# Sixteen-column products of a hybrid decoder kernel, moved beside its first two projection units

## The chip, the cores and the metric

The kernel runs on all 8 cores of one Trainium2 chip, each with its own engines: TensorE (PE, with PEld for its weight loads), VectorE (DVE), ScalarE (ACT), GpSimd (POOL) and SyncE (SP), which here only issues transfers. The metric is the device time in microseconds of the slowest core.

## The reference

One layer, fp32, 2048 positions of 1024 features:

```python
h = rms_norm(x, norm_pre[l])
proj = jnp.einsum('bld,dn->bln', h, w_in[l])
(gdn_qkv, gdn_z, gdn_b, gdn_a, d_q, d_k, d_v, d_z,
 s_b, s_c, s_x, s_z, merge_logits) = jnp.split(proj, split_at, axis=-1)
...
y_a = gdn_branch(...)        # k, v, q: causal conv of 4 taps, SiLU; beta and g come from gdn_b, gdn_a
y_b = diff_attn_branch(...)
y_c = short_conv_branch(...)
branch_out = jnp.einsum('blkw,kwd->blkd', branches, w_branch[l])
merged = jnp.sum(gates * branch_out, axis=2)
x = x + rms_norm(jnp.einsum('bld,de->ble', merged, w_out[l]), norm_post[l])
```

`gdn_b` and `gdn_a` together are only 8 columns of `w_in` (4 heads each). The change concerns them, and the two projections of 128 columns that run first.

## The kernel before

Every core computes keys and values of all positions and queries, gates and output of its own 256. The first third of the program is a list of "full" units, `FULL` (L64): unit u takes 128 columns of `w_in`, u 0 to 3 and so on, over all positions. A unit is 4 blocks, one for each group `rb` of R = 512 positions; a block is 8 contraction tiles `k` of three fp32r matmuls each (`mm3`, L952 to L954: high by high, high by low, low by high), 24 in all, accumulated in one PSUM bank. Unit 2, `AB`, is the 8-column one: its weights are kept as 16 columns (high and low halves side by side, `w_ab`), so a block of it is 16 matmuls (L979), 64 in the unit.

`BLOCKS` sets the order on PE: for each `rb` the blocks of unit 0 and 1, then all of unit 2, then unit 3 and on. Block n goes to bank n modulo 7, and PE waits until DVE has emptied the block that was there before. After both blocks of a group PE multiplies the summed squares by ones (L993, "the row sum" below) into bank 7; ACT makes the RMS scale of it (`row_scale`: Ln, Exp into `rs_pre` or `rs_own`), and DVE scales the blocks into `raw` (`take_block`), then runs the convolution over a whole unit (`finish_unit`, four passes over 2048 columns); ACT does SiLU and stores.

The input x arrives in 8 pieces of 4 tiles (half a group, 1 MB), into two buffers, `stage[0]` and `stage[1]`; those of the first group are loaded in smaller parts. For each tile ACT writes `xT_hi` (`x_high`), DVE `xT_lo` (`x_low`), and PE waits for `xT_lo` tile by tile in units 0 and 1. The squares `x_sq` of the first piece are made by DVE, the others by ACT; POOL adds them, 7 adds for each group. SP loads piece n when `xT_lo` and the squares of piece n-2 are done (L560 to L562).

Weights alternate between two slots. Slot 0 holds unit 0 in two halves, and its low half is made by DVE for tiles 0 to 3 and by POOL for 4 to 7. Slot 1 (unit 1) is loaded whole after x, ACT copies its high part, DVE makes its low part after the first group's `x_low`. For later units SP loads a slot when PE has finished its unit, ACT makes the high part (`wide_high`), POOL the low part (`wide_low`). ACT takes these in an order written out by hand: the copy for the unit after next stands behind the SiLU of an earlier unit. DVE's order is by hand too: the `take_block` of group rb-1 stand behind both `x_low` of group rb.

Of the kernel before, what the change touches and what calls it, by code (L numbers as in the profile page):

```python
# [21 lines left out]
F32 = mybir.dt.float32  # L22
F32R = mybir.dt.float32r
ALU = mybir.AluOpType
# [41 lines left out]
AB = 2  # L66
FULL.insert(AB, ("ab", 0, COL_B))
WIDE = [u for u in range(len(FULL)) if u != AB]

# [21 lines left out]
FULL_BANKS, BEAT_BANKS = 7, 5  # L91
# [38 lines left out]
def block_bank(n):  # L130
    return n % (FULL_BANKS if BLOCKS[n][0] < AB + 2 else BEAT_BANKS)

# [52 lines left out]
def build(nc, x_pieces, x_own, consts_in, vecs_in, w_full, w_ab_in, w_own, alibi_in, a_log, dt_bias, lam_vecs,  # L185
          norm_post, w_branch, w_out, out):
    with ExitStack() as ctx:
# [244 lines left out]
        wab_split = sem("wab_split")  # L432
# [9 lines left out]
        first_w_ld = (ow_ld[0], wf_ld[0])  # L442
# [10 lines left out]
        kT_ld, cumB_ld = sems("kT_ld", 2), sems("cumB_ld", 2)  # L453
        low_st, ktok_st = sems("low_st", 2), sems("ktok_st", 2)
# [14 lines left out]
        gate_ld = [(s, 0) for s in sems("gate_ld", 2)] + [(s, 16 * TILES // 2) for s in vT_ld]  # L469
# [5 lines left out]
        for u, (kind, _, _) in enumerate(FULL[:BEAT_UNIT]):  # L475
            so_far[slot(u)] += 0 if kind == "ab" else 16
            stored_after.append(so_far[slot(u)])
# [75 lines left out]
        def _(sp):  # L553
# [111 lines left out]
            sp.wait_ge(ss_mm, RB)  # L665
            sp.wait_ge(conv_done, CONVS.index(LAST_SECOND) + 1)
# [159 lines left out]
        def _(pool):  # L826
# [6 lines left out]
            def wide_low(g):  # L833
                pool.wait_ge(wf_hi, g + 2)
# [3 lines left out]
            def own_low(o):  # L838
# [8 lines left out]
            pool.wait_ge(wf_hi, 2)  # L847
            pool.wait_ge(wf_lo, 1)
            ks = slice(KT // 2, KT)
            tt(as_r(full_raw[0])[:, ks, :], full_raw[0][:, ks, :], as_r(full_hi[0])[:, ks, :].bitcast(F32), ALU.subtract  # L850
               ).then_inc(wf_lo, 1)
# [97 lines left out]
        def _(pe):  # L949
# [11 lines left out]
            def full_block(u, rb):  # L961
# [3 lines left out]
                if u == AB:  # L965
                    pe.wait_ge(wab_split, 2)
                else:

                    pe.wait_ge(wf_lo, WIDE.index(u) + (1 if n == 0 else 2))
# [1266 lines left out]
```

## Time and profile before

| | us |
|---|---|
| median of 3 runs | 907.47 (900.1 to 907.52) |
| the profiled execution: span of its slowest core, core 2 | 916.5 |
| spans of its 8 cores | 888.0 to 916.5 |
| busy in core 2: PE, PEld, DVE, ACT, POOL | 840.5, 730.7, 510.9, 353.7, 386.7 |
| share of PE in the chain that ended last | 60% (DMA 19%, DVE 11%) |

No other time of the profiled execution is recorded than its spans, so the span is taken as its own time; it is 9 us above the median. Starts and stretches below count from the start of core 2's span. PE's matmuls are pipelined: the time that one costs is the distance to the next one's start, not its own duration.

### The profile page before, as it was taken

The numbers are of one execution on the slowest core, as the hardware profiler recorded it, in microseconds if no ns is written. First come the engines' busy times: TensorE is split into PE (matmuls) and PEld (weight loads), VectorE is DVE, ScalarE is ACT, GpSimd is POOL, SyncE is SP. The second block draws the span as 40 slices with busy tenths as digits, with TensorE's granted clock in tenths as the row PEclk, the third lists the DMA queues.
The fourth block names the chain that finished last, engine by engine and source line by source line (L and its number), as shares of the span: only waits on it lengthen the run. The fifth ranks groups of instructions, "written<-read, shape, count | busy, mean of one in ns | idle before, by whom it ended". The sixth has DMA issues, their size and how long they took to land.

```text
span 916.5 us, 13716 instructions; the slowest of 8 cores (888.0 to 916.5 us)
## 1 busy us (share of the span) xinstructions
PE 840.5 (92%) x5193; PEld 730.7 (80%) x5193; DVE 510.9 (56%) x938; ACT 353.7 (39%) x671; POOL 386.7 (42%) x227
## 2 busy tenths in 40 slices
PE   3999999999987979989989999999996799999787
PEld 2765888888866857868979999989985699999776
DVE  6987538666211249769543354545515575563793
ACT  5762113111544545300322333324334456655742
POOL 3871111120432424111455666647645386634560
PEclk9999999999989989999989999989997799999999
DMA  7431112116698779451797767656688655817941
GB/s 209 138 115 69 69 69 69 69 70 115 143 179 194 203 203 260 109 168 58 192 259 177 188 183 217 179 138 171 215 192 247 186 134 172 224 42 218 314 152 47
DMA packets 113730, 145.72 MB, mean 159 GB/s; under 512 B 32192, under 2 KB 80512, under 8 KB 110208
## 3 DMA queue, kind: packets, MB, share of 16 engines
q1 hardware_dynamic: 104944, 121.73, 49.3%
q10 hardware_dynamic: 8720, 23.11, 8.8%
q8 instruction: 42, 0.69, 0.3%
q14 instruction: 24, 0.20, 0.1%
HBM read 108.08 MB, written 36.73 MB: 158 GB/s over the span
## 4 chain that ended last, share of the span: by engine, by line
PE 60%; DMA 19%; DVE 11%; SPq 4%; issue 2%; ACT 2%; POOL 1%; DVEq 0%; ACTq 0%
PE bank L952 14%; PE bank L954 13%; PE bank L953 13%; PE bank L958 8%; DMA low_all<-dec 7%; DMA gates<-gate_st 5%; DVE xT_lo L1712 4%; PE bank L1180 2%; DVE inv_prod L1709 2%; PE bank L1215 2%; PE bank L979 2%; DMA stage<-x_pieces 2%; PE bank L1201 2%; DVE s_buf L1712 1%; SPq L653 1%
## 5 line engine op out<-in xcount | busy, mean ns | idle before, releaser
L828 POOL TENSOR_TENSOR w_r<-w_slot,w_r 128x1024 fp32r<-128x1024 f32 (+1 forms) x69 | 179.8, 2606 | 250.0 <-ACT w_r L1311 247.2
L952 PE MATMUL bank<-xT_hi,w_r 128*128 128x512 f32 x512 | 208.6, 407 | 20.9 <-DVE xT_lo L1712 16.1
L953 PE MATMUL bank<-xT_lo,w_r 128*128 128x512 f32 x512 | 203.0, 397 | 0.0
L954 PE MATMUL bank<-xT_hi,w_r 128*128 128x512 f32 x512 | 202.9, 396 | 0.0
L952 PE MATMUL bank<-xo_hi,w_r 128*128 128x256 f32 (+1 forms) x448 | 133.6, 298 | 11.2 <-DVE gate_st L1709 9.3
L1311 ACT ACTIVATE w_r<-w_slot 128x1024 fp32r<-128x1024 f32 (+1 forms) x73 | 74.5, 1040 | 178.0 <-DMA w_slot<-w_full 95.6
L952 PEld LDWEIGHTS bank<-xT_hi,w_r 128*128 128x128 f32 x512 | 98.6, 193 | 47.5 <-DVE xT_lo L1712 12.0
L953 PE MATMUL bank<-xo_lo,w_r 128*128 128x256 f32 (+1 forms) x448 | 129.0, 288 | 0.0
L954 PE MATMUL bank<-xo_hi,w_r 128*128 128x256 f32 (+1 forms) x448 | 128.7, 287 | 0.0
L954 PEld LDWEIGHTS bank<-xT_hi,w_r 128*128 128x128 f32 x512 | 98.3, 192 | 21.2
L953 PEld LDWEIGHTS bank<-xT_lo,w_r 128*128 128x128 f32 x512 | 98.8, 193 | 20.2 <-issue 0.7
L952 PEld LDWEIGHTS bank<-xo_hi,w_r 128*128 128x128 f32 x448 | 87.5, 195 | 13.9 <-issue 10.3
L953 PEld LDWEIGHTS bank<-xo_lo,w_r 128*128 128x128 f32 x448 | 87.7, 196 | 0.6 <-issue 0.2
L954 PEld LDWEIGHTS bank<-xo_hi,w_r 128*128 128x128 f32 x448 | 87.6, 196 | 0.0
L1712 DVE SCALAR_TENSOR_TENSOR stage<-raw,vec,stage 128x2048 f32<-128x2048 f32 x24 | 64.5, 2688 | 0.9
L828 POOL TENSOR_TENSOR raw<-raw,stage 128x512 fp32r<-128x512 f32 x16 | 17.5, 1094 | 92.7 <-ACT stage L1311 92.7
L1709 DVE TENSOR_TENSOR inv_prod<-inv_Tt,inv_L 128x2 f32<-128x2 f32 (+45 forms) x122 | 46.4, 420 | 9.2 <-DMA inv_L<-low_all 9.1
L1709 DVE TENSOR_TENSOR state<-state_d,bank 128x512 f32<-128x512 f32 x15 | 10.3, 688 | 70.4 <-PE bank L958 70.3
L2068 DVE CUSTOM_DVE_ANT_0 s_buf<-bank,alibi 128x512 f32<-128x512 f32 x64 | 40.2, 669 | 16.7 <-PE bank L1180 16.4
L1712 DVE SCALAR_TENSOR_TENSOR xT_lo<-stage,vec,xT_hi 128x512 fp32r<-128x512 f32 x32 | 47.5, 1540 | 2.3 <-ACT xT_hi L1311 2.2
L828 POOL TENSOR_TENSOR pairM<-low,consts 128x512 f32<-128x512 f32 x16 | 20.8, 1302 | 65.9 <-DMA ktok<-ktok_all 65.9
L828 POOL TENSOR_TENSOR wb_lo<-wb_raw,wb_hi 128x512 fp32r<-128x512 f32 x24 | 36.9, 1570 | 21.8 <-ACT wb_hi L1311 21.8
(213 smaller groups left out, 1490.9 us busy)
## 6 DMA issues: line engine op xcount, KB each, us to landing
w_slot<-w_own SPq DMA_DIRECT2D x56, 512.0 KB, 4.7
kv_saved<-stage ACTq DMA_DIRECT2D x8, 1024.0 KB, 4.0
k_in<-k_parts SPq DMA_DIRECT2D x8, 1024.0 KB, 14.0
w_slot<-w_full SPq DMA_DIRECT2D x15, 512.0 KB, 4.6
stage<-x_pieces SPq DMA_DIRECT2D x6, 1024.0 KB, 5.9
wb_raw<-w_branch SPq DMA_DIRECT2D x24, 256.0 KB, 6.4
kT<-kv_saved SPq DMA_DIRECT2D x16, 256.0 KB, 5.8
dec<-cum_rows SPq DMA_DIRECT2D x16, 256.0 KB, 5.7
```

What stands on the lines that cost most here:

```text
L828: return pool.tensor_tensor(out_, a, b, op)
L952: pe.matmul(dst, lhs[0], rhs[0], start=first, stop=False)
L953: pe.matmul(dst, lhs[0], rhs[1], start=False, stop=False)
L954: return pe.matmul(dst, lhs[1], rhs[0], start=False, stop=last)
L958: last = pe.matmul(dst[:, h * P:(h + 1) * P], lhs[:, h, :], rhs[:, h, :], start=True, stop=True)
L979: last = pe.matmul(dst[0:4 * H, :], w_ab[:, k, :], x[:, k, cols], start=start, stop=stop)
L1180: last = pe.matmul(bank[n % SCORE_BANKS][:, 0:w], q_in[:, h, m, part, t * P:(t + 1) * P].bitcast(F32R), k_in[h % 2][:, m, g * R:g * R + w] ...
L1201: last = pe.transpose(dst[:, k * P:(k + 1) * P], s_buf[j % 2][:, 0, at:at + P], ident)
L1311: return act.activation(out_, in_, func, **kw)
L1709: return dve.tensor_tensor(out_, a, b, op)
L1712: return dve.scalar_tensor_tensor(out_, a, s, b, op0, op1)
L2068: dve.tensor_tensor_reduce(s_buf[p][:, m, g * R:g * R + w], bank[n % SCORE_BANKS][:, 0:w], alibi[:, t, g * R:g * R + w], 1.0, -3e38, ALU.a ...
```

## The change

The 16-column unit leaves `FULL`. Its products are issued as four blocks beside units 0 and 1, into banks 3 to 6: in group 0 after both blocks, in groups 1 and 2 between unit 0's and unit 1's block, in group 3 after both. Units 0 and 1 keep three banks among them. The first block of both units is interleaved by contraction tile. For that both units' weights are loaded, copied and subtracted in halves (ACT's copies in `x_high`, DVE's subtractions in `x_low`), all low halves on DVE; ACT makes the first piece's squares; the split of `w_ab` stands before group 1. The scaled results of the small blocks go to `x_sq` after `take_block` of group 3 (`take_ab`, behind all adds and all four small blocks). SP's wait for the last odd unit's convolution stands at the third `load_gram` in place of before the first.

```diff
-AB = 2
-FULL.insert(AB, ("ab", 0, COL_B))
-WIDE = [u for u in range(len(FULL)) if u != AB]
+AB = 1
+WIDE = list(range(len(FULL)))
...
-FULL_BANKS, BEAT_BANKS = 7, 5
+EARLY_BANKS, BEAT_BANKS = 3, 5
+AB_BANK = 3
...
 def block_bank(n):
-    return n % (FULL_BANKS if BLOCKS[n][0] < AB + 2 else BEAT_BANKS)
+    if n < 2 * RB:
+        return n % EARLY_BANKS
+    if n < 3 * RB:
+        return (2, 0, 1, 3)[n - 2 * RB]
+    return (n - 2 * RB) % BEAT_BANKS
...
-            load_first_w(0)
+            load_first_w(0, 0)
             load_first_x(0, 1)
+            load_first_w(1, 0)
             load_first_x(1, 2)
             load_first_x(2, 4)
-            load_first_w(1)
+            load_first_w(0, 1)
+            load_first_w(1, 1)
             load_first_x(4, 6)
             load_first_x(6, 8)
-            load_wide(1)
...
+            def first_blocks():
+                for k in range(KT):
+                    pe.wait_ge(x_lo_done, k + 1)
+                    for u in range(2):
+                        pe.wait_ge(wf_lo, 2 * (k // (KT // 2)) + u + 1)
+                        last = mm3(bank[u][:, :], (as_r(full_hi[u])[:, k, :], as_r(full_raw[u])[:, k, :]),
+                                   (xT_hi[:, k, 0:R], xT_lo[:, k, 0:R]), k == 0, k == KT - 1)
...
+            def ab_block(rb):
+                pe.wait_ge(ab_step, 2)
+                for k in range(KT):
+                    for x, start, stop in ((xT_hi, k == 0, False), (xT_lo, False, k == KT - 1)):
+                        last = pe.matmul(bank[AB_BANK + rb][0:4 * H, :], w_ab[:, k, :], x[:, k, rb * R:(rb + 1) * R],
+                                         start=start, stop=stop)
+                last.then_inc(ab_step, 1)
+
             for rb in range(RB):
-                full_block(0, rb)
-                full_block(1, rb)
+                if rb == 0:
+                    first_blocks()
+                    ab_block(0)
+                elif rb < RB - 1:
+                    full_block(0, rb)
+                    ab_block(rb)
+                    full_block(1, rb)
+                else:
+                    full_block(0, rb)
+                    full_block(1, rb)
+                    ab_block(rb)
...
+                    if k == 1 and rb == 0:
+                        first_high(1, 0)
                     if k == KT // 2 and rb == 0:
-                        first_high(1)
+                        first_high(0, 1)
+                        first_high(1, 1)
                     f(xT_hi[:, k, rb * R:(rb + 1) * R], x[:, kk, :], ACT.Copy, scale=vec[:, VEC_PRE + k:VEC_PRE + k + 1]
                       ).then_inc(x_hi_done, 1)
+                    if k and rb == 0:
+                        x_square((k - 1) // (KT // 2), (k - 1) % (KT // 2))
...
-                    if n == 0:
-                        tt(x_sq[:, kk, :], x[:, kk, :], x[:, kk, :], ALU.mult).then_inc(sq_ready, 1)
+                    if n == 0 and kk == 0:
+                        first_low(1, 0)
+                if n == 0:
+                    first_low(0, 1)
+                    first_low(1, 1)
...
             x_low(0)
             x_low(1)
-            tt(as_r(full_raw[1])[:, :, :], full_raw[1][:, :, :], as_r(full_hi[1])[:, :, :].bitcast(F32), ALU.subtract
-               ).then_inc(wf_lo, 1)
+            dve.wait_ge(small_ld, 80)
+            dve.wait_ge(ab_step, 1)
+            tt(w_ab[:, :, 2 * H:4 * H], w_ab_raw[:, :, :], w_ab[:, :, 0:2 * H].bitcast(F32), ALU.subtract
+               ).then_inc(ab_step, 1)
...
             for u in range(2):
                 take_block(u, RB - 1)
+            for rb in range(RB):
+                take_ab(rb)
             for u in range(2):
                 finish_unit(u)
```

On PE, in group 1, the rows of the changed order around the place between unit 0's and unit 1's block (the weights `w_r2`, `w_r0` are unit 0's high and low, `w_r3`, `w_r1` unit 1's; `w_ab` has 16 columns):

```order
L956 MATMUL bank2<-xT_hi_99,w_r0_85 128x512
L994 MATMUL bank4<-xT_hi_99,w_ab_72 16x512
L994 MATMUL bank4<-xT_lo_100,w_ab_72 16x512
...
L954 MATMUL bank0<-xT_hi_99,w_r3_88 128x512
L955 MATMUL bank0<-xT_lo_100,w_r3_88 128x512
L956 MATMUL bank0<-xT_hi_99,w_r1_86 128x512
```

The 16 small matmuls of bank 4 stand here. Before, unit 1's first matmul followed unit 0's last one, and all 64 small matmuls stood after the fourth row sum.

On ACT, the rows before that follow the table load at the start of the program:

```order
L1311 ACTIVATE w_r2_87<-w_slot0_75 128x512
L1311 ACTIVATE xT_hi_99<-stage0_96,vec_50 128x512 x4
L1311 ACTIVATE w_r2_87<-w_slot0_75 128x512
L1311 ACTIVATE xT_hi_99<-stage1_97,vec_50 128x512 x4
L1311 ACTIVATE w_r3_88<-w_slot1_76 128x1024
L1311 ACTIVATE x_sq_82<-stage1_97 128x512 x4
```

The same place of the change:

```order
L1332 ACTIVATE xT_hi_99<-stage0_96,vec_50 128x512
L1332 ACTIVATE w_r3_88<-w_slot1_76 128x512
L1332 ACTIVATE xT_hi_99<-stage0_96,vec_50 128x512
L1332 ACTIVATE x_sq_82<-stage0_96 128x512
...
L1332 ACTIVATE x_sq_82<-stage0_96 128x512
L1332 ACTIVATE w_r2_87<-w_slot0_75 128x512
L1332 ACTIVATE w_r3_88<-w_slot1_76 128x512
L1332 ACTIVATE xT_hi_99<-stage1_97,vec_50 128x512
L1332 ACTIVATE x_sq_82<-stage0_96 128x512
```

The fourth square of the first piece, on which the load of group 1's first piece waits, now stands behind both second weight halves and the fifth `xT_hi`.

On DVE, the same start, before:

```order
L1709 TENSOR_TENSOR w_r0_85<-w_slot0_75,w_r2_87 128x512
L1712 SCALAR_TENSOR_TENSOR xT_lo_100<-stage0_96,vec_50,xT_hi_99 128x512
L1709 TENSOR_TENSOR x_sq_82<-stage0_96 128x512
...
L1712 SCALAR_TENSOR_TENSOR xT_lo_100<-stage1_97,vec_50,xT_hi_99 128x512 x4
L1709 TENSOR_TENSOR w_r1_86<-w_slot1_76,w_r3_88 128x1024
```

And in the change:

```order
L1735 TENSOR_TENSOR w_r0_85<-w_slot0_75,w_r2_87 128x512
L1738 SCALAR_TENSOR_TENSOR xT_lo_100<-stage0_96,vec_50,xT_hi_99 128x512
L1735 TENSOR_TENSOR w_r1_86<-w_slot1_76,w_r3_88 128x512
L1738 SCALAR_TENSOR_TENSOR xT_lo_100<-stage0_96,vec_50,xT_hi_99 128x512 x3
L1735 TENSOR_TENSOR w_r0_85<-w_slot0_75,w_r2_87 128x512
L1735 TENSOR_TENSOR w_r1_86<-w_slot1_76,w_r3_88 128x512
L1738 SCALAR_TENSOR_TENSOR xT_lo_100<-stage1_97,vec_50,xT_hi_99 128x512 x4
L1735 TENSOR_TENSOR w_ab_72<-w_ab_raw_73,w_ab_72 128x8x8
```

Four squares left DVE, and two weight halves now stand ahead of the second piece's `xT_lo`.

## Rows read from the trace of the kernel before

**Rows 1.** Chain that ended last, first 112 us: start us, us, what.
```profile
50.53 9.72 DVE xT_lo L1712 x6
...
72.82 14.83 PE bank L979 x64
```

**Rows 2.** Busy time by stretch, core 2; columns in the first line.
```profile
core 2: us, PE busy (x) PEld busy (x) DVE busy (x) ACT busy (x) POOL busy (x), PEclk, DMA share, GB/s
9.30:23.50 14.20, 9.09 (x24) 4.86 (x24) 13.48 (x13) 9.55 (x15) 9.13 (x6) 1.00 0.76 243
...
64.00:72.80 8.80, 8.80 (x30) 6.67 (x31) 1.58 (x8) 0.20 (x1) 1.03 (x1) 0.81 0.17 61
```

**Rows 3.** Timeline, DVE: start us, us, engine line op out<-in xcount.
```profile
8.46 0.75 DVE L1712 SCALAR_TENSOR_TENSOR xT_lo<-stage,vec,xT_hi 128x512 fp32r<-128x512 f32 x1 [1.55 <-ACT xT_hi L1311]
...
9.12 0.68 DVE L1709 TENSOR_TENSOR x_sq<-stage 128x512 f32<-128x512 f32 x1
...
14.42 6.86 DVE L1712 SCALAR_TENSOR_TENSOR xT_lo<-stage,vec,xT_hi 128x512 fp32r<-128x512 f32 x4
...
21.20 2.30 DVE L1709 TENSOR_TENSOR w_r<-w_slot,w_r 128x1024 fp32r<-128x1024 f32 x1
23.42 13.67 DVE L1712 SCALAR_TENSOR_TENSOR xT_lo<-stage,vec,xT_hi 128x512 fp32r<-128x512 f32 x8
```

**Rows 4.** Timeline, SP's issues and ACT; in brackets idle us before, and its end.
```profile
9.02 0.74 SPq L587 DMA_DIRECT2D w_ab_raw<-w_ab  x1
...
9.74 0.72 ACT L1311 ACTIVATE xT_hi<-stage,vec 128x512 fp32r<-128x512 f32 x1 [1.40 <-DMA stage<-x_pieces]
...
13.09 0.63 ACT L1311 ACTIVATE w_r<-w_slot 128x512 fp32r<-128x512 f32 x1 [0.62 <-DMA stage<-x_pieces]
...
14.59 7.20 SPq L562 DMA_DIRECT2D stage<-x_pieces  x2
...
22.46 2.56 ACT L1311 ACTIVATE xT_hi<-stage,vec 128x512 fp32r<-128x512 f32 x4 [1.07 <-DMA stage<-x_pieces]
...
34.41 0.63 ACT L1311 ACTIVATE rs_pre<-rs_pre 128x512 f32<-128x512 f32 x1
```

**Rows 5.** Timeline, PE: a row sum and the next matmul, then two slow matmuls.
```profile
43.39 1.02 PE L993 MATMUL bank<-x_acc,consts 128*128 128x512 f32 x2
43.85 0.79 PE L952 MATMUL bank<-xT_hi,w_r 128*128 128x512 f32 x1
...
64.82 0.63 PE L952 MATMUL bank<-xT_hi,w_r 128*128 128x512 f32 x1
65.25 0.63 PE L953 MATMUL bank<-xT_lo,w_r 128*128 128x512 f32 x1
```

**Rows 6.** The same chain: unit 3's first matmul, and the transposes behind its 96.
```profile
87.65 0.23 PE bank L952
...
109.43 1.11 PE bank L1003 x16
```

**Rows 7.** Timeline, DVE, ACT and POOL after the fourth group.
```profile
74.31 1.29 DVE L1709 TENSOR_TENSOR raw<-bank,rs_own 128x512 f32<-128x512 f32 x2 [8.73 <-ACT rs_own L1311]
...
75.24 2.41 POOL L828 TENSOR_TENSOR w_r<-w_slot,w_r 128x1024 fp32r<-128x1024 f32 x1 [10.20 <-ACT w_r L1311]
...
85.80 1.28 DVE L1761 TENSOR_SCALAR stage<-raw,vec 128x2048 f32<-128x2048 f32 x1
...
94.28 1.92 ACT L1311 ACTIVATE stage<-stage 128x2048 f32<-128x2048 f32 x1 [6.44 <-DVE stage L1712]
...
94.54 1.87 DVE L1709 TENSOR_TENSOR raw<-bank,rs_pre 16x512 f32<-16x512 f32 x3
```

**Rows 8.** Timeline, ACT: unit 5's weights after unit 3 has ended.
```profile
113.53 1.06 ACT L1311 ACTIVATE w_r<-w_slot 128x1024 fp32r<-128x1024 f32 x1 [15.80 <-DMA w_slot<-w_full]
```

**Rows 9.** DMA issues, first 100 us: count, KB each, median us to landing.
```profile
stage<-x_pieces SPq DMA_DIRECT2D x6, 1024.0 KB, 5.9
...
w_ab_raw<-w_ab SPq DMA_DIRECT2D x1, 32.0 KB, 10.9
```

More of the change, by code:

```diff
@@ L474, in build @@
         stored_after, so_far = [], [0, 0]
-        for u, (kind, _, _) in enumerate(FULL[:BEAT_UNIT]):
-            so_far[slot(u)] += 0 if kind == "ab" else 16
+        for u in range(BEAT_UNIT):
+            so_far[slot(u)] += 16
             stored_after.append(so_far[slot(u)])
@@ L973, in full_block @@
                         pe.wait_ge(x_lo_done, KT * rb + k + 1)
-                    if n == 0 and k == KT // 2:
-                        pe.wait_ge(wf_lo, 2)
-                    if u == AB:
-                        for x, start, stop in ((xT_hi, k == 0, False), (xT_lo, False, k == KT - 1)):
-                            last = pe.matmul(dst[0:4 * H, :], w_ab[:, k, :], x[:, k, cols], start=start, stop=stop)
-                    else:
-                        g = WIDE.index(u)
-                        last = mm3(dst[:, :], (as_r(full_hi[g % 2])[:, k, :], as_r(full_raw[g % 2])[:, k, :]),
-                                   (xT_hi[:, k, cols], xT_lo[:, k, cols]), k == 0, k == KT - 1)
@@ L984, in full_block @@
-                last.then_inc(block_mm, 1)
-            for rb in range(RB):
-                full_block(0, rb)
-                full_block(1, rb)
+                    last = mm3(dst[:, :], (as_r(full_hi[u % 2])[:, k, :], as_r(full_raw[u % 2])[:, k, :]),
+                               (xT_hi[:, k, cols], xT_lo[:, k, cols]), k == 0, k == KT - 1)
+                last.then_inc(block_mm, 1)
+            def first_blocks():
[5 more added lines that the diff above has]
+                                   (xT_hi[:, k, 0:R], xT_lo[:, k, 0:R]), k == 0, k == KT - 1)
+                        if k == KT - 1:
+                            last.then_inc(block_mm, 1)
@@ L998, in _ @@
                 if u == AB + 1:
-                    pe.wait_ge(evac, UNIT_END[AB])
+                    pe.wait_ge(ab_step, 2 + 2 * RB)
                     pe.wait_ge(rs_ln, RB)
                     for c in range(TILES):
-                        at = GDN_CONV - 1 + c * P
-                        last = pe.transpose(bank[7][:, 4 * H * c:4 * H * (c + 1)], raw[slot(AB)][0:4 * H, at:at + P],
+                        rb, at = c // (R // P), c % (R // P) * P
+                        last = pe.transpose(bank[7][:, 4 * H * c:4 * H * (c + 1)], x_sq[0:4 * H, rb, at:at + P],
                                             ident[0:4 * H, 0:4 * H])
@@ L1382, in _ @@
             x_high(1)
-            wide_high(1)
-            x_squares(1)
+            x_square(1, KT // 2 - 1)
+            act.wait_ge(small_ld, 80)
+            f(w_ab[:, :, 0:2 * H], w_ab_raw[:, :, :], ACT.Copy).then_inc(ab_step, 1)
             for rb in range(1, RB):
@@ L1388, in _ @@
                 row_scale(rb - 1)
-            act.wait_ge(small_ld, 80)
-            f(w_ab[:, :, 0:2 * H], w_ab_raw[:, :, :], ACT.Copy).then_inc(wab_split, 1)
             act.wait_ge(lam_step, 2)
             f(lam_s[:, 2:4], lam_s[:, 0:2], ACT.Exp).then_inc(lam_step, 1)
+            wide_high(2)
             row_scale(RB - 1)
-            wide_high(2)
             def full_unit(u):
@@ L1441, in _ @@
                 full_unit(u)
-                if u + 3 in WIDE and 3 <= WIDE.index(u + 3) <= WIDE.index(BEAT_UNIT + 1):
-                    wide_high(WIDE.index(u + 3))
+                if u + 3 <= BEAT_UNIT + 1:
+                    wide_high(u + 3)
                 if u == AB + 1:
```

78 lines of the change are left out of this document (36 added, 42 removed).

## The prediction

> **What bounds the kernel now.** I read the chain of waits first. In its first 73 us PE is not the link: the chain stands on DVE's `xT_lo`, as in the piece at 50.53, most of the time [rows 1]; then it passes to PE, and the 64 small matmuls are one unbroken link of 14.83 us. The stretches say the same: until 64 us DVE is almost without a gap while PE issues 24 matmuls in 14.2 us, and when PE comes free of it, the granted clock is 0.81 for 8.8 us [rows 2]. So there is an early stage in which PE has idle time, and behind it work of 14.8 us that needs nothing but x and `w_ab`. From 87.65 us, when unit 3 starts, to 240 us PE shows no wait worth a row; what is gained at 87.65 is gained at 240. The question is how much of the 14.8 us the idle time can take, and whether the start-up is hurt.
>
> **Prices.** A small matmul costs 14.83/64 = 0.232 us [rows 1], a block of 16 of them 3.71. A unit's 96 matmuls take 109.43 - 87.65 = 21.78 us [rows 6], so a block of 24 costs 5.45. A row sum costs 43.85 - 43.39 = 0.46 [rows 5]. At the low clock a matmul costs 65.25 - 64.82 = 0.43 in place of 0.227 [rows 5], the 1.2 GHz level in place of 2.4. One `xT_lo` takes 0.75 us while POOL is idle, 6.86/4 = 1.72 while POOL adds squares [rows 3].
>
> **Step 1, the first group.** DVE loses four squares (4 x 0.68) and the whole low part of unit 1 (2.30), and gains three weight halves (0.69 alone by the 0.68 of a like operation, 2.30/2 = 1.15 beside POOL) and the 0.2 us split of `w_ab` [rows 3]. That is about 1.8 us less work, but it comes in another order. At 243 GB/s [rows 2] each 256 KB of weights put ahead of x costs 1.07 us: tile 1 comes at 10.8 in place of 9.74, tile 4 at 13.09 + 2.1 = 15.2 [rows 4]. ACT then has two weight halves (0.63 each) and one `xT_hi` (0.64) before DVE can go on with tile 4, at 17.1. DVE meanwhile makes its two low halves, 16.3 to 18.6, beside POOL, and then four `xT_lo` at 1.72: 25.5. With the `w_ab` split it starts group 1 at 25.7, not at 23.4 [rows 3]: 2.3 us late. `w_ab` itself lands 10.9 us after its issue at 9.0 [rows 4, 9], at 19.9, before ACT and DVE come to it at 22 and 25. The load of group 1's first piece hangs on the fourth square, issued at 14.59 before [rows 4], and this square moves to 17.7 by the same list; with 5.9 us to land [rows 9], up to the 7.9 of before (14.59 to 22.46 [rows 4]), the piece is there at 23.6 to 25.6, just covered. The bounds for this step are 0 (the savings on DVE show in full) and 4 us (a late piece adds to it).
>
> PE gains nothing lasting here. The interleaved first blocks follow `xT_lo` (six matmuls, 1.4 us, for each 1.7), and end at 27; the small block and the row sum bring it to 31, and from then on it again follows `xT_lo` through unit 0's block of group 1.
>
> **Step 2, where PE takes over.** Group 1's last `xT_lo` ends at 37.1 before (23.42 + 13.67 [rows 3]), and at 39.4 now. From there PE has without a break: three matmuls 0.7, five blocks 27.2, three small blocks 11.1, three row sums 1.4: 40.4 us, up to 79.8. Is it really without a break? Group 2's `xT_lo` ends near 53 and group 3's near 66 (63.9 before plus 2.3), while PE comes to the last tile of group 3 only near 70; so DVE, the bound before, is no longer late. Three banks: unit 1's block of group rb takes the bank that DVE empties right after `x_low` of the group, for which the scale is ready early (35.0 for group 0 [rows 4]); the small block of 3.71 us lies between, so it hides the 0.67 us. I cost the banks at 0. If the small block weren't there, up to 0.7 us each time would show.
>
> After the thin stretch before 39.4 the clock may be low, as it was at 64.8 for nine matmuls, 9 x 0.2 = 1.8 us [rows 5]. Other stretches without long waits kept it. Bounds 0 and 1.8; I take 1.0. Unit 3 (now unit 2) then starts at 80.8 where it started at 87.65: **6.8 us earlier**. Of the 14.83 us, 3.71 stay in the open by construction (the fourth small block), 2.3 go to the later start, and the rest is idle time that PE didn't have.
>
> **Step 3, the weights behind it.** The small unit was also cover. Unit 2's weights can be loaded only when unit 0's last block ends. By the row of a later unit, ACT's copy starts 113.53 - 109.4 = 4.1 us after that [rows 8]; 1.06 for it and 2.41 on POOL [rows 7, 8] make 7.6. PE has 5.45 + 3.71 + 0.46 = 9.6 us of work: covered, with 2 to spare. Unit 3's weights hang on a longer row: scale 1.3, two evacuations 1.29, four small ones 2.5 (1.87/3 each), convolution 8.5 (85.80 to 94.28), SiLU 1.92, copy 1.06, POOL 2.41 [rows 7, 8]: 19 us against the 21.8 us of unit 2 on PE. Covered too, with 2.8 to spare; before, the small unit gave 14.8 more. The moved wait of SP for the last odd convolution I cost at 0: it frees the first `kT` load alone, and the trace shows no wait for that one.
>
> **The sum.** 87.65 - 80.8 = 6.8 us; with step 1 and the clock at their ends 10.1 and 4.3. The later stages wait for transfers that their own steps issue, on every core alike, so I let the shift through. Against the profiled execution that is 916.5 to 909.7. The median is 9 us lower, by its cores' later stages, not by this one: 907.5 - 6.8 = **901 us**.
>
> **Rivals.**
> - *Clean start*, chance 0.17: the savings on DVE offset the later x, and no clock is lost. For it: DVE does have less work. Against: ACT's order puts four operations between tile 3 and tile 4. 907.5 - 10.1 = 897.
> - *Clock*, 0.12: in the profile three matmuls at a time with waits up to 1.2 us between them ran at the high level from 13.3 us on, but after such a stretch the low one was granted [rows 2, 5]. If the now longer thin start holds the low level, 48 matmuls by 0.2 us of delay and a late small block push PE's take-over 4 us out: gain 3, 904.5. [...]
> - *Given back*, 0.13: cores differ by more than this in the later, transfer-bound stages, and a shift of 7 us is taken up by a wait there. 907.
> - *Three banks*, 0.08, the slower side: unit 1's block waits for DVE to empty its bank, and this stands behind both `x_low` and the scale of the group before, which itself stands behind ACT's squares. It decides from the point where the evacuation comes more than 3.71 us after unit 0's block. For it: DVE and ACT are now chained to PE in every group. Against: the scale was ready at 35.0, 2 us before `x_low` ended [rows 4]. If each of three groups lost a block's 5.45 us, the gain of 6.8 would be a loss of 9.5: 917.
> - The forecast itself, 0.50.
>
> **Range and chances.** The executions shown spread by 7 us, so a shift below 1% (9 us) is what a measurement of this kernel can't tell from no change. The range goes from 891 (a gain of 9, between the forecast and the clean start, from the fastest execution, 900.1) to 908 (given back), which leaves out the banks and the far low end. Faster by over 1%: most of the clean start, and a third of the forecast by that spread: 0.32. Slower by over 1%: the banks, 0.08. Within: 0.60.
>
> **What would show it.** On PE no run of 64 small matmuls, but four of 3.7 us; unit 2 starts near 81 us; between 40 and 80 us PE has no wait and the clock is 1.00. DVE's group 1 starts near 25.7. PE waits for `w_r` from POOL neither before unit 2 nor before unit 3. The forecast is wrong if PE waits for `raw` from DVE in groups 1 to 3, if `xT_lo` of group 1 ends after 41, or if the kernel after 240 us takes longer than before.

## The result and the profile after

The kernel before took 907.74 us in the median of 20 executions and the changed kernel 898.55 us, also of 20. Eight of these last 20 fell in a slower state, in which cores of one die show a lower granted clock; the ratio leaves such executions out, and the other twelve have a median of 893.2 us. The ratio is 0.9867, with a 95% interval of 0.9832 to 0.9901: 9 to 15 us less, where I had said 6.8. A second series on another chip gave 0.989 (0.9854 to 0.9926). The metric is the slowest of 8 cores, and which core that is depends on the late, transfer-bound stages. The mean span of four cores moves less: from 894.9 to 887.3 us on cores 0 to 3 of that second series (each +-0.5; here and below +- is one standard error) and from 894.3 to 888.4 on cores 4 to 7 (+-0.6 and +-0.9). So 6 to 8 us are common to all cores.

Milestones of the profiled executions, means over the 8 cores, in us from each core's start:

| | before | changed | less |
|---|---|---|---|
| transposes of the small results (unit 3's end, now unit 2's) | 108.4 | 100.2 | 8.2 |
| first `kT` of the Gram stage used | 235.4 | 227.3 | 8.1 |
| last `kT` used | 354.4 | 344.2 | 10.2 |
| last tile of the wide units begun | 435.0 | 426.6 | 8.4 |
| first scores of the attention | 682.7 | 673.9 | 8.8 |

The 8.2 us are there at the transposes and are carried through. What the ratio shows beyond them (9 to 15 us) I can't put down to a step; it stays open. Core 2 of the profiled execution before was an outlier (916.5), so its span against 894.9 after is no measure of it. One profiled execution fixes such a milestone only to about 1.5 us: the changed kernel has its transposes at 100.2 and at 100.5 us, and `sp_wait_back` below, which has the same program up to there, at 101.8.

The changed kernel by stretch, core 7, the slowest (the columns are in the first line); this answers to [rows 2]:

```profile
core 7: us, PE busy (x) PEld busy (x) DVE busy (x) ACT busy (x) POOL busy (x), PEclk, DMA share, GB/s
9.30:23.50 14.20, 10.91 (x30) 7.59 (x30) 10.12 (x8) 10.27 (x19) 7.71 (x6) 1.00 0.78 242
23.50:40.00 16.50, 16.36 (x67) 10.21 (x67) 13.76 (x15) 12.11 (x21) 11.45 (x8) 1.00 0.45 149
40.00:64.00 24.00, 24.00 (x104) 16.83 (x102) 24.00 (x18) 18.20 (x32) 19.74 (x13) 1.00 0.31 118
64.00:72.80 8.80, 8.80 (x39) 7.12 (x38) 1.88 (x8) 1.52 (x3) 2.58 (x2) 1.00 0.16 58
```

From 23.5 us PE is filled: 104 matmuls in the 24 us to 64. The 1.00 of the first row holds for its end alone: up to 19.5 us the matmuls stand 0.43 us apart. Between 64 and 72.8 us, where the granted clock had been 0.81, it is 1.00. Before, PE of core 2 had waited for `xT_lo` three times from 60 to 64 us, 0.7 to 0.8 us each, and then ran at the low level for some 3.5 us; so did cores 0 and 6, the other five not.

The chain that ended last, first 80 us, core 7 (start, us, what), in place of [rows 1]:

```profile
15.50 1.32 DVE xT_lo L1738
16.82 3.40 DVE w_r L1735 x2
20.21 2.07 DVE xT_lo L1738 x2
22.28 1.25 issue
23.53 3.48 DVE xT_lo L1738 x2
27.06 0.50 PE bank L954
...
28.72 3.69 PE bank L994 x16
32.42 0.86 PE bank L1014 x2
...
38.76 3.72 PE bank L994 x16
...
54.30 3.72 PE bank L994 x16
...
75.28 3.72 PE bank L994 x16
79.00 0.86 PE bank L1014 x2
```

The chain passes from DVE's `xT_lo` to PE at 27.06 us and never goes back. The 64 small matmuls (L994) are four pieces of 3.7 us, and unit 2 starts behind the row sum at 79.9 us (predicted 80.8). I had PE take over at 39.4 us. PE's waits say the same for this core, from 8 to 110 us; all of them end by 22 us:

```profile
PE bank L954 <- DVE xT_lo L1738: 9.7, 2, 9.1
PE bank L954 <- DVE w_r L1735: 2.7, 1, 2.7
```

(In us in total, times, longest; 9.1 is the wait for the very first tile.) Before, the same view of core 2:

```profile
PE bank L952 <- DVE xT_lo L1712: 16.1, 10, 9.4
PE bank L952 <- DVE w_r L1709: 1.3, 1, 1.3
```

Why group 1 was quicker shows in DVE and POOL of core 7 (start, us, ..., in brackets idle time before; the eight `xT_lo` of group 1 begin at 27.07):

```profile
27.07 5.86 DVE L1738 SCALAR_TENSOR_TENSOR xT_lo<-stage,vec,xT_hi 128x512 fp32r<-128x512 f32 x4
33.18 2.74 DVE L1738 SCALAR_TENSOR_TENSOR xT_lo<-stage,vec,xT_hi 128x512 fp32r<-128x512 f32 x4 [0.25 <-ACT xT_hi L1332]
```
```profile
29.11 3.26 POOL L835 TENSOR_TENSOR x_acc<-x_acc,x_sq 128x512 f32<-128x512 f32 x2
35.59 6.06 POOL L835 TENSOR_TENSOR x_acc<-x_acc,x_sq 128x512 f32<-128x512 f32 x4 [3.21 <-ACT x_sq L1332]
```

The last four take 0.69 us each, while POOL stands idle for 3.21 us; beside POOL one takes 1.7. Group 1 needs 8.8 us and ends at 35.9. Over the 8 cores it starts at 24.2 to 27.1 us (predicted 25.7), takes 8.5 to 11.6 us (predicted 13.67) and ends at 34.2 to 35.9 (predicted 39.4). Where it takes the full 11.6 us, on core 1, PE does catch up with it and waits twice, 0.73 us each; on core 3 (10.6 us) once, 0.71. Before, POOL came to group 1 with its additions of group 0 unfinished and was never idle in it; core 2:

```profile
28.17 1.56 POOL L828 TENSOR_TENSOR x_acc<-x_sq 128x512 f32<-128x512 f32 x1
29.87 10.23 POOL L828 TENSOR_TENSOR x_acc<-x_acc,x_sq 128x512 f32<-128x512 f32 x6
```

In the changed kernel POOL has lost unit 0's half weights, is early by that, and waits for ACT's squares: on core 7 1.07, 3.21 and 0.47 us. The squares are later too, for the second piece of group 1 lands later: at 27.9 to 32.4 us over the 8 cores, at 26.1 to 28.5 before.

**An account of the 8.2 us.** Up to the transposes PE has, at the high clock, 288 matmuls of three wide units at 0.227 us, 64 small ones at 0.232 and four row sums at 0.86: 83.6 us, the same in both kernels. (The 0.86 holds the slower matmul behind each row sum, so these four aren't counted as matmuls at the low clock.) Means over the cores: before, the first matmul starts at 9.0 us and 17.5 matmuls run at the low clock, 0.2 us more each, 3.5 us; 108.4 - 9.0 - 3.5 - 83.6 leaves 12.3 us of stalls. Changed: 9.3 us, 13.5 matmuls or 2.7 us, and 100.2 - 9.3 - 2.7 - 83.6 leaves 4.6 us of stalls. So 7.7 us of the gain are stalls that are gone, 0.8 is clock, and the first matmul gives back 0.3.

### The profile page after: what moved, and what is told of

It reads as the page before. It is cut to its first block, busy times and chain, and to the rows that moved or that the text cites. A ratio compares the mean times of both kernels' runs of the same rounds, so it can differ in the third digit from the quotient of the medians.

```text
span 894.9 us, 13718 instructions; the slowest of 8 cores (877.4 to 894.9 us)
## 1 busy us (share of the span) xinstructions
PE 829.0 (93%) x5193; PEld 722.8 (81%) x5193; DVE 505.1 (56%) x936; ACT 355.5 (40%) x676; POOL 380.7 (43%) x226
## 4 chain that ended last, share of the span: by engine, by line
PE 72%; DMA 14%; DVE 6%; SPq 3%; issue 2%; ACT 2%; POOL 1%; DVEq 0%; ACTq 0%
PE bank L954 17%; PE bank L956 16%; PE bank L955 16%; PE bank L960 10%; DMA kT<-kv_saved 5%; DMA gates<-gate_st 4%; PE bank L1236 2%; PE bank L1201 2%; PE bank L1222 2%; PE bank L994 2%; DVE s_buf L1738 1%; PE bank L1156 1%; DMA stage<-x_pieces 1%; PE bank L1180 1%; DMA wb_raw<-w_branch 1%
## 5 line engine op out<-in xcount | busy, mean ns | idle before, releaser
L835 POOL TENSOR_TENSOR w_r<-w_slot,w_r 128x1024 fp32r<-128x1024 f32 x68 | 175.5, 2581 | 223.7 <-ACT w_r L1332 220.9
L954 PEld LDWEIGHTS bank<-xT_hi,w_r 128*128 128x128 f32 x512 | 97.7, 191 | 38.7 <-DVE xT_lo L1738 11.6
L1738 DVE SCALAR_TENSOR_TENSOR stage<-raw,vec,stage 128x2048 f32<-128x2048 f32 x24 | 66.7, 2777 | 0.9
L1735 DVE TENSOR_TENSOR state<-state_d,bank 128x512 f32<-128x512 f32 x15 | 10.3, 687 | 69.9 <-PE bank L960 69.9
L2100 DVE CUSTOM_DVE_ANT_0 s_buf<-bank,alibi 128x512 f32<-128x512 f32 x64 | 40.1, 669 | 13.6 <-PE bank L1201 13.3
L1738 DVE SCALAR_TENSOR_TENSOR xT_lo<-stage,vec,xT_hi 128x512 fp32r<-128x512 f32 x32 | 42.6, 1385 | 2.9 <-ACT xT_hi L1332 2.9
## 6 DMA issues: line engine op xcount, KB each, us to landing
k_in<-k_parts SPq DMA_DIRECT2D x8, 1024.0 KB, 15.7
```

What stands on the lines that cost most here:

```text
L835: return pool.tensor_tensor(out_, a, b, op)
L954: pe.matmul(dst, lhs[0], rhs[0], start=first, stop=False)
L1735: return dve.tensor_tensor(out_, a, b, op)
L1738: return dve.scalar_tensor_tensor(out_, a, s, b, op0, op1)
L2100: dve.tensor_tensor_reduce(s_buf[p][:, m, g * R:g * R + w], bank[n % SCORE_BANKS][:, 0:w], alibi[:, t, g * R:g * R + w], 1.0, -3e38, ALU.a ...
```

## The experiments

On the chip of the first four, cores 4 to 7 had a mean granted clock of 0.95 or less in every execution of every kernel, the one before included, and cores 0 to 3 one near 0.975 in most. So these four are read on cores 0 to 3: the time of the transposes, and the mean span (before 894.4 +-0.8). The changed kernel wasn't run on that chip; its transposes on cores 0 to 3 stand at 100.15 and 100.06 us in the two profiled executions that there are, against 108.8 before: 8.7 us. By the slowest core, mostly one of cores 4 to 7, the medians are 918.3, 915.3, 918.4 and 924.4 us for `small_late`, `old_start`, `small0_twice` and `small_twice`, and 918.0 before; no ratio is on record for them.

### The interleaved start without the early small blocks (`small_late`)

```diff
 for rb in range(RB):
     if rb == 0:
         first_blocks()
-        ab_block(0)
-    elif rb < RB - 1: full_block(0, rb); ab_block(rb); full_block(1, rb)
     else:
         full_block(0, rb); full_block(1, rb)
-        ab_block(rb)
     ... row sum ...
+for rb in range(RB): ab_block(rb)
```
DVE takes the small results after `finish_unit` of units 0 and 1.

> The changed kernel with all four small blocks put back behind the fourth row sum (and their scaling behind the first two convolutions), the interleaved start kept. Theory A (PE has no wait from the end of group 0, 27 us, so the place of the small blocks is nearly the whole gain): the transposes behind the first later unit start near 108 us, as before, and the time is within 3 us of before (ratio 0.997 to 1.003). Theory B (the interleaved start brings a part of its own): transposes at 105 or earlier, 3 to 5 us faster than before (ratio near 0.995). Theory C (the later x of the new start costs 2.3 us): transposes near 110.5, ratio 1.0025.

Measured: transposes at 107.4 us against 108.8 before and 100.1 in the changed kernel; mean span 892.8 +-1.0. The interleaved start alone gives 1.4 us, which is no more than two executions of one program can differ by. And the trace shows what the small block between unit 0's and unit 1's block of a group covers. PE on core 7, from 27 to 110 us:

```profile
PE bank L954 <- issue: 2.2, 1, 2.2
PE bank L954 <- DVE xT_lo L1734: 1.8, 4, 0.7
```

The 2.2 us end at 39.90. The view names no releaser for them, but DVE empties the bank that unit 1's block needs just ahead of it:

```profile
39.11 1.29 DVE L1731 TENSOR_TENSOR raw<-bank,rs_pre 128x512 f32<-128x512 f32 x2 [2.49 <-ACT rs_pre L1328]
```

So PE waits for a bank there, on three cores for 2.0 to 2.2 us. I had put this wait at up to 0.7 us, with the scale ready before `x_low` ends; here DVE waits 2.49 us for it. In the changed kernel DVE does the same on core 7, at 38.41 us and behind the same 2.49 us, and PE comes to the block at 42.5.

### The early small blocks without the interleaved start (`old_start`)

```diff
-first_blocks()
+full_block(0, 0); full_block(1, 0)
 ab_block(0)
```
The weights' loads, copies and subtractions and the first squares are as before.

> The changed kernel with the old start: weights of unit 1 loaded and split whole, first squares on DVE, unit 0's block and then unit 1's block in group 0, the small blocks kept beside the units. Theory A (the small blocks' place is the gain): PE's group 1 starts about 34 us in place of 33, then it has no wait; transposes at 101.5 to 103, some 6 to 7 us ahead of before, ratio 0.990 to 0.993. Theory B (the interleaved start is what lets PE go without a wait): transposes near 105, ratio near 0.996. Theory C (the new start costs 2.3 us): transposes near 98, ratio below 0.986.

Measured: transposes at 102.4, mean span 889.5 +-0.9. The small blocks alone give 6.4 us of the 8.7; with the 1.4 of the start that is 7.8, so the two parts about add up. PE has no wait behind 27 us here either, on any core, and 20.5 matmuls at the low clock in place of 13.5. Group 1's eight `xT_lo` take 11.6 to 13.4 us here, nearly as before, and yet PE doesn't wait for them: it comes to group 1 at 33.9 us in the mean, against 31.0 in the changed kernel. So a quick group 1 isn't needed for PE to be the bound; PE's own work ahead of it can be enough.

### Each small block of groups 1 and 2 issued twice (`small_twice`), that of group 0 twice (`small0_twice`)

```diff
-for k in range(KT):
+for k in [k for _ in range(1 if rb else 2) for k in range(KT)]:     # small0_twice
```
The products are computed again from the start, so the result is the same, with 3.7 us more PE work (7.4 in `small_twice`).

> The changed kernel with the small block of group 0 computed twice, 16 more matmuls or 3.7 us of PE work at 28 to 32 us. Theory A (PE is without a wait from 27 us): all 3.7 us show, transposes 3.7 us later than in the changed kernel (near 104), ratio to before near 0.991. Theory P, the prediction's step (PE goes back to waiting for xT_lo until the last tile of group 1 at 39.4 us): the 3.7 us vanish in that wait, transposes as in the changed kernel, ratio as it (0.987).

> The changed kernel with the small blocks of groups 1 and 2 computed twice, 7.4 us more PE work between 39 and 60 us; this sets the early stage back to within 1 us of before (transposes near 107.7 against 108.4). Theory A: the time comes back to within 2 us of before (ratio 0.998 to 1.001), since nothing behind the early stage has changed. Theory D (3 to 4 us of the gain come from a later stage: banks, the moved wait of SP): it stays 3 to 4 us faster than before, ratio near 0.996. Theory E (idle time is left between 39 and 60 us): transposes stay near 100 to 102 us.

Measured: `small0_twice` 104.1 us at the transposes, 4.0 later than the changed kernel, and a mean span of 889.8 +-1.3. `small_twice` 107.8, 7.6 later, and 895.4 +-1.2, back at the time before. So a block of 3.7 us added at 28.5 us shows in full: PE has no idle time left behind it, already in group 1. Had PE followed `xT_lo` to 39.4 us, as I predicted, most of it would have vanished. Core 1, PE's waits from 8 to 110 us, none of them behind 22 us:

```profile
PE bank L954 <- DVE xT_lo L1738: 10.1, 2, 9.4
PE bank L954 <- DVE w_r L1735: 2.2, 1, 2.2
```

The later stages give nothing of their own that these cores show: with 7.6 us lost at the transposes, the rest of the time is that of the kernel before.

### The changed kernel again (`changed`), the base of the next three

> The changed kernel itself, on the same chip as the three below, as their base. Both theories: 10 to 13 us below the kernel before by the slowest core, and the transposes of the small results 8.1 us earlier (100.7 us on the mean of the undisturbed cores, 108.8 before).

Measured: 896.45 against 904.73 us, transposes at 100.5 on the mean of the 8 cores. Group 1's `xT_lo` end at 35.0 to 37.1 here, and PE waits for them 0.6 to 1.5 us on 5 cores: in this execution the two are about even at 36 us.

### GpSimd kept at work in group 1 (`pool_busy`)

```diff
+if rb == 1 and step == 2:
+    pool.wait_ge(acc_done, added)
+    for n in range(4): tt(raw[n % 2][...], acc, acc, ALU.add)     # into room that is overwritten later
```

> Four idle additions of 128x512 are put on GpSimd after its third addition of group 1, where it idled from 32.4 to 35.6 us; nothing else changes. Theory A (group 1's `xT_lo` were quicker than my 1.71 us each because GpSimd stood idle beside the last four, 0.69 us each): those four take 1.5 to 1.7 us each, the last of the eight ends at 39 to 41 us in place of 35.9, TensorE waits at the last tiles of unit 0's block of group 1, and the transposes come 1.5 to 2.5 us later. Rival: the pace of `xT_lo` is set by ScalarE's copies and the transfers, not by GpSimd; the last `xT_lo` stays at 36 us and the time within 0.5 us.

Measured: 898.4 us (ratio 0.9922, 0.9884 to 0.996, against 0.989), transposes at 101.3. The last `xT_lo` of group 1 end at 36.4 to 38.9 us, 37.5 in the mean, against 35.9 in the run before it. DVE and POOL, core 0:

```profile
27.27 11.64 DVE L1743 SCALAR_TENSOR_TENSOR xT_lo<-stage,vec,xT_hi 128x512 fp32r<-128x512 f32 x8
```
```profile
32.65 5.71 POOL L835 TENSOR_TENSOR raw<-x_acc 128x512 f32<-128x512 f32 x4
```

For `xT_lo` the direction is Theory A's: the eight take 11.3 us in the mean against 10.3, and no core is under 10.8 where some had 8.5; the other 0.6 of the 1.6 us is a later start. The size is less than I expected, for the four extra additions take 1.43 us each and leave `xT_lo` at 1.45, not 1.7. For the time Theory A isn't shown: PE waits for `xT_lo` no longer than in the run before it (0.7 against 0.6 us in the mean of the cores), the 0.8 us at the transposes is within what two executions differ by, and the intervals of the ratios overlap. So POOL's idle time explains part of why the term of 13.67 us was too large, not all of it.

### The small block of group 0 woven into the first blocks (`woven`)

```diff
 for u in range(2): ... mm3(bank[u] ...)
+for x, start, stop in ((xT_hi, ...), (xT_lo, ...)):
+    last = pe.matmul(bank[AB_BANK][0:4 * H, :], w_ab[:, k, :], x[:, k, 0:R], ...)
```
`w_ab` is loaded behind x's first tile, and split by ACT and DVE beside the first weights.

> The small products of group 0 are woven tile by tile into the interleaved first blocks, with their weights loaded and split early. Theory A (TensorE follows `xT_lo` to 27 us and never waits again): the 3.7 us block at 28.6 falls into the gaps, group 1 starts at 29.4 and its last tile, `xT_lo` at 35.9, then ends it at 36.7 against 38.8; so 1.5 to 2.1 us less at the transposes and in the total. Theory B (the first 28 us are bound by what TensorE issues at the slower clock until 19.5 us): the woven matmuls only lengthen that stretch, 0 to 1 us gained or even lost.

Measured: transposes at 100.2 (100.5 in the changed kernel), ratio 0.9921 (0.9888 to 0.9955): no gain. Theory A missed. Theory B has the number, but `woven_warm` below takes its mechanism away. PE comes to group 1 1.7 us sooner in the mean (28.8 against 30.5), and waits for its tiles on every core, 0.9 to 2.6 us. PE of core 7 (from 27 to 110 us):

```profile
PE bank L954 <- DVE xT_lo L1742: 2.2, 3, 0.7
```

Group 1's last `xT_lo` ends at 35.4 to 38.6 us, no earlier than without the weaving, and that is the new end of the start-up.

### The same, with PE at work before its first tile (`woven_warm`)

```diff
+for n in range(14):     # zeros, into bank 7
+    pe.matmul(bank[7][:, 0:P], raw[0][:, at:at + P], raw[0][:, at + P:at + 2 * P], start=True, stop=True)
```

> The woven kernel with 14 plain 128x128 matmuls of zeros on TensorE in its idle time before 9 us, so that it comes to the first blocks having worked. Theory A: the matmuls of 14 to 19.5 us may be quick (0.23 instead of 0.43 us) but TensorE then waits for `xT_lo`, so within 0.5 us of the woven kernel. Theory B (the slower clock costs): 2 to 3 us less than the woven kernel at the transposes.

Measured: transposes at 100.1, ratio 0.9898 (0.9862 to 0.9935). The 14 matmuls stand as 28 in the trace. On core 3 they fill 1.35 to 7.1 us, and the first real ones already stand 0.23 us apart:

```profile
1.35 5.74 PE L1007 MATMUL bank<-raw 128*128 128x128 f32 x28 [1.35 <-POOL raw L840]
...
8.76 0.39 PE L957 MATMUL bank<-xT_lo,w_r 128*128 128x512 f32 x1
8.99 0.40 PE L958 MATMUL bank<-xT_hi,w_r 128*128 128x512 f32 x1
```

In the woven kernel the same core's matmuls stood 0.43 us apart until 15.7 us:

```profile
14.39 0.63 PE L990 MATMUL bank<-xT_hi,w_ab 128*16 128x512 f32 x1
14.81 0.63 PE L990 MATMUL bank<-xT_lo,w_ab 128*16 128x512 f32 x1
```

No matmul of cores 0, 1 and 3 is left at the low clock, where the woven kernel had 9 to 13, and the time of the transposes is the same (99.2 to 100.6 us on them, 99.7 to 100.8 in the woven kernel). On the other five cores the low level came back before or soon after the first real matmul. So on these three cores the low clock at the start costs nothing that shows, while PE waits for `xT_lo` behind it.

### GpSimd held back in group 1 (`quiet16`, `quiet12`)

```diff
 need(pool, ss_mm, rb - 1)
+if rb == 1:
+    pool.wait_ge(x_lo_done, KT + 8)     # quiet12: KT + 4
```
on top of `woven_warm`.

> The woven kernel with TensorE's idle matmuls ahead, and GpSimd made to wait with its additions of group 1 until all eight `xT_lo` of group 1 are done, so that VectorE writes them with GpSimd at rest. Theory A (what is left of the start is the pace of `xT_lo` beside GpSimd, 1.7 us a tile against 0.7 to 0.75 alone): the last `xT_lo` of group 1 at 32 to 33 us in place of 36, and the transposes 2 to 3 us earlier than 100.1; of this group 2 may give back 1 to 2 us, since ScalarE's squares of group 1's second half now wait for the late additions (to about 38 us) and group 2's pieces load behind them. Rival: the last `xT_lo` is held by the pieces' load and ScalarE's copies, and the transposes stay within 0.5 us of 100.1.

> As the last, but GpSimd waits only for the first four `xT_lo` of group 1. Theory A: the first four take 0.7 us each and the last four 1.5 to 1.7 us: the last ends at 34 to 35 us, 1 to 2 us less at the transposes than 100.1, and nothing is given back in group 2. Rival: within 0.5 us of 100.1.

Measured: transposes at 104.3 and 101.5, ratios 0.9929 and 0.9903, on another chip than `woven_warm`. Both are no better. In `quiet16` the last `xT_lo` of group 1 comes at 32.3 to 33.2 us on four cores, as Theory A says, but at 35.7 to 37.0 on the others. And with GpSimd at rest, beside all but the first tile at most, the eight still take 8.6 to 9.9 us, not 8 times 0.7: on every core DVE waits 2.1 to 4.4 us for `xT_hi` of the second piece, and ACT for that piece to land, so the rival has its share. Core 7, DVE and ACT:

```profile
30.42 2.74 DVE L1750 SCALAR_TENSOR_TENSOR xT_lo<-stage,vec,xT_hi 128x512 fp32r<-128x512 f32 x4 [2.23 <-ACT xT_hi L1343]
```
```profile
29.66 2.57 ACT L1343 ACTIVATE xT_hi<-stage,vec 128x512 fp32r<-128x512 f32 x4 [2.31 <-DMA stage<-x_pieces]
```

And PE then waits 1.7 to 2.2 us at 39 to 44 us, on every core. Core 7, ACT, DVE and PE:

```profile
37.44 0.63 ACT L1343 ACTIVATE x_sq<-stage 128x512 f32<-128x512 f32 x1 [0.80 <-POOL x_acc L835]
37.98 0.67 ACT L1343 ACTIVATE rs_pre<-bank,vec 128x512 f32<-128x512 f32 x1
38.68 0.63 ACT L1343 ACTIVATE rs_pre<-rs_pre 128x512 f32<-128x512 f32 x1
```
```profile
39.41 1.29 DVE L1747 TENSOR_TENSOR raw<-bank,rs_pre 128x512 f32<-128x512 f32 x2 [6.25 <-ACT rs_pre L1343]
```
```profile
40.20 0.77 PE L958 MATMUL bank<-xT_hi,w_r 128*128 128x512 f32 x1 [2.19 <-issue]
40.76 0.63 PE L959 MATMUL bank<-xT_lo,w_r 128*128 128x512 f32 x1
```

This is the chain of the rival *Three banks*: POOL's late additions hold ACT's squares, these hold the scale of group 0, DVE waits 6.25 us for it and PE for the bank that DVE empties; and the next matmuls run at the low clock, 0.43 us apart. I had looked only for time lost with group 2's pieces. More was given back than won.

### SyncE's wait for the last odd convolution, put back (`sp_wait_back`)

```diff
 sp.wait_ge(tab_mm, 1)
+sp.wait_ge(conv_done, CONVS.index(LAST_SECOND) + 1)
...
-if c == DECS // 2: sp.wait_ge(conv_done, CONVS.index(LAST_SECOND) + 1)
```

> The changed kernel with SyncE's wait for the last convolution put back where the kernel before has it, ahead of the first Gram loads. The prediction costed this move at nothing. Theory A: the transposes at 100.5 us and everything after them as in the changed kernel, within 0.5 us. Rival (the move brought part of the gain behind 108 us): the first Gram products and the total 1 to 2 us later, with the transposes unchanged.

Measured: 911.11 us, ratio 1.0039 (1.0008 to 1.0069). All of the gain is gone, and more. The transposes are at 101.8 us, the first `kT` at 229.6, but the last one at 357.6 in place of 344.2: 13.4 us. Of these 1.6 are there at the transposes already, ahead of anything that the edit can touch, and 11.8 come behind them, far more than the 1 to 2 us that I allowed the rival. SP's issues on core 7, changed kernel:

```profile
196.31 0.39 SPq L640 DMA_DIRECT2D kT<-kv_saved  x1
196.75 0.50 SPq L644 DMA_DIRECT2D dec<-cum_rows  x1
212.46 0.33 SPq L561 DMA_DIRECT2D w_slot<-w_full  x1
```

and with the wait put back:

```profile
224.09 0.39 SPq L638 DMA_DIRECT2D kT<-kv_saved  x1
224.53 0.50 SPq L642 DMA_DIRECT2D dec<-cum_rows  x1
225.08 0.42 SPq L561 DMA_DIRECT2D w_slot<-w_full  x1
```

ACT's copy of these weights, first in the changed kernel, then with the wait put back:

```profile
216.92 1.07 ACT L1332 ACTIVATE w_r<-w_slot 128x1024 fp32r<-128x1024 f32 x1 [13.07 <-DMA w_slot<-w_full]
```
```profile
232.29 1.06 ACT L1331 ACTIVATE w_r<-w_slot 128x1024 fp32r<-128x1024 f32 x1 [26.06 <-DMA w_slot<-w_full]
```

With the small unit out of the list every later unit moves by one place, and its slot (its number modulo 2) changes. The last odd convolution was the last but one, and is now the very last: it ends at 224 us. SP stands in this wait, the next weights' load is queued behind it 12.6 us late, ACT waits for them 13 us longer and comes late to the Gram stage, where PE then waits for it:

```profile
PE bank L1046 <- ACT bank L1331: 16.9, 7, 4.7
PE bank L1046 <- DMA kT<-kv_saved: 5.8, 3, 3.5
```

In the changed kernel the same core has 1.7 us of the first kind:

```profile
PE bank L1047 <- DMA kT<-kv_saved: 11.3, 6, 2.8
PE bank L1047 <- ACT bank L1332: 1.7, 1, 1.7
```

### The same move in the kernel before (`before_sp_moved`)

> The kernel before with nothing but SyncE's wait for the last odd convolution moved to where the changed kernel has it. In the changed kernel the numbering of the units makes this the very last convolution, and with the wait at its old place the time is 14 us longer; in the kernel before it is the last but one. Theory A: there the wait ends at 206.7 us and hides nothing that is needed, so the time stays within 1 us of the kernel before, and the move brings no part of the gain by itself. Rival: the earlier loads are worth 1 to 3 us here too, which would be the part of the total gain (12 us by the slowest core) that exceeds the 8.1 us at the transposes.

The edit also has SyncE wait for the transposes (`tab_mm`) in place of the fourth row sum (`ss_mm`), as the changed kernel does.

Measured: 907.91 against 908.89 us, ratio 0.9982 (0.9945 to 1.0019); the transposes at 108.4, the last `kT` at 354.5 (354.4 before). The move alone brings nothing that can be measured. It belongs to the change as a guard: it gains nothing, but without it the change would have been no gain.

## Why the prediction came out as it did

The total came out in the range, 2.5 us below the predicted 901. That it is so near is luck: by the ratio the gain is 9 to 15 us where I had 6.8, and at the transposes, where I had worked it out, it is 8.2. The gain was under-sized, and I gave "faster by over 1%" only 0.32.

- **Step 1, group 1's start.** Predicted 25.7 us, measured 24.2 to 27.1, 25.6 in the mean. The sum is right, two of its terms are off and cancel: DVE's two low halves of the second piece take up to 3.5 us beside POOL, 2.9 in the mean, not 2.3, and begin at 15.5 us, not 16.3.
- **"PE gains nothing lasting here ... from then on it again follows `xT_lo` through unit 0's block of group 1."** This failed. On 6 of 8 cores PE never waits behind 27 us. `small0_twice` shows it independently: all 3.7 us of extra work at 28.5 us reach the transposes (4.0 measured).
- **Step 2, the term of 13.67 us for group 1's eight `xT_lo`.** This is the mis-sized term behind it. All cores but one had 12.7 to 13.7 us before, with POOL at work throughout; I moved the row as it stood, though the change takes work from POOL. It measured 8.5 to 11.6 us, 9.6 in the mean.
- **Step 2, 40.4 us of work without a break.** Without a break is right, but it starts at 27 us and not at 39.4. The sum of PE's own work from there would have been, at my prices, 27 + 3.7 + 0.5 for the rest of group 0, and six blocks, three small ones and three row sums, 45.2: 76.4. I never wrote it down beside the 79.8, and it is the one that holds, at a price that I had too low: a row sum costs 0.86 us and not 0.46, for the matmul behind it is 0.63 in place of 0.23 from its follower. Four times 0.4 more and 0.3 of waits give 78.3; measured in the mean is 100.2 - 21.8 = 78.4.
- **The clock, 1.0 us lost.** None was lost where I had it, behind 39.4 us: every core has 1.00 from 25.4 us to beyond 240. Cores 2 and 6 had the low level once more ahead of that, from about 21.5 to 25 us, behind a wait of 2.1 us that ended at 20.0 and 20.6 us. Without it my forecast was 79.8, 1.4 us over the measured mean, and before, the mean was 108.4 - 21.8 = 86.6 where core 2 had 87.65. From 87.65 - 80.8 = 6.8 to 86.6 - 78.4 = 8.2.
- **Three banks at 0.** Right for the changed kernel, and by the cover that I named. What it costs without it, 2.2 us in `small_late`, I had at 0.7, for I had the scale of group 0 ready at 35.0 us. On six cores DVE waited 1.0 to 2.5 us for it, and began to empty the banks at 36.2 to 38.4.
- **Step 3, the weights.** Right: ACT copies unit 2's weights at 73.55, POOL is done with them at 77.1, PE needs them at 79.9. No wait for them before unit 3 either.
- **SP's moved wait at 0.** The number is right for the change as it stands, the reason wasn't. I wrote that it frees the first `kT` load alone. It frees a weights' load too, and the renumbering of the units had put the wait's end 17 us later (224.1 against 206.8 before). Unmoved it costs 11.8 us behind the transposes.
- **The later stages pass the shift through.** Right: 8.2 us at the transposes, 8.4 at the last block, 8.8 at the first scores.

Of the rivals, *Clean start* came nearest in its second half: no clock was lost behind the start. *Clock* fell: 13.5 matmuls ran at the low clock where 17.5 did before, far from the 48 of that rival, and `woven_warm` took all of them away on three cores without a gain. On core 7 the high level was granted from 19.5 us, with the waits at the tiles still in the loop, and it stayed. The Trainium skill ("TensorE: Matmul & The Clock Gate", section "Loop structure matters more than you think") says that a loop with a long DMA wait between every matmul leaves the engine cold. The trace agrees for the one long wait here, 9.1 us ahead of the first tile of core 7, behind which the matmuls stood 0.43 us apart; its later waits were 2.7 and 0.6 us, with several matmuls between them. *Given back* fell with the milestones. *Three banks* fell for this kernel with PE's waits, but its chain is real: `quiet16` shows it link by link.

What stays open in part: why group 1's `xT_lo` take 8.5 us on one core and 11.6 on another in the same execution. With POOL kept at work it is 10.8 to 12.9 (`pool_busy`, against 8.5 to 11.8 in the run beside it). Within the changed kernel it goes with the landing of the group's second piece: 27.9 and 28.8 us on cores 1 and 3 (11.6 and 10.6 us), 30.2 to 32.4 us on the others (8.5 to 10.4), where POOL runs out of squares and the tiles behind it are quick. One core of `woven` (30.1 and 13.6 us) doesn't fit, and no run here moves the landing alone. No version that I ran beats the changed kernel beyond the interval.

## What to carry to other kernels

Where a stage has two engines in turn as its bound, work out both ends, each engine's own work and the feed from the other, for each group: the later one holds, and a piece moved into idle time is free only up to the point where the receiver's own work takes over. A duration measured beside another engine's work can't be moved to a place where that engine has less of it. When a unit leaves a list, look at everything that is chosen by its number modulo something: here a wait for "the last odd one" became a wait for the last, and at its old place it takes the whole gain.

## What the runs showed of the hardware

- One `xT_lo` (three operands, two of them tensors in SBUF) takes 0.69 us while POOL is idle. Beside POOL's additions each took about 1.7 us, and so did each addition: PE's waits for its tiles stand at 34.13 and 35.82 us on core 1, 1.69 apart. With VectorE at rest the additions stand 1.43 us apart (`quiet16`, core 7, 34.67 to 38.97 us). So the two run one for one at 1.7 us, less than the 2.1 of both in turn, and VectorE bears nearly all of the loss. The Trainium skill ("SBUF — State Buffer", section "Who interferes with whom") says that a VectorE instruction with two inputs in SBUF contends with a GpSimd one that reads SBUF; the rows agree.
- Where POOL added a tensor to itself four times (`pool_busy`), an addition took 1.43 us, and the `xT_lo` beside it stood 1.45 us apart, not 1.7.
- Matmuls of zeros in the idle time before the first tile (28 in the trace, 1.35 to 7.1 us) had the first real matmul of core 3 run at the high clock, at 8.4 us in place of 15.7, over gaps of 1.3 and 2.1 us. So it was on cores 0 and 1. On the other five the low level was granted again from 8.5 to 11.1 us on, until 14.5 to 18.8; the gaps ahead of their first real matmul were 1.5 to 3.3 us.
- A row sum (a plain fp32 matmul of 128x128 by 512, two entries in the trace) between fp32r matmuls costs 0.86 us: 0.46 to the next matmul's start, and 0.40 more because that matmul stands 0.63 us from its follower and not 0.23.
